# Five FFN units of a decoder trunk run on uncentred rows; row loads, page keys and query banks reordered

### Which function is being tuned?

```python
def _layer_norm(x, g, b):
    mu = xf.mean(-1, keepdims=True)
    var = jnp.square(xf - mu).mean(-1, keepdims=True)
    y = (xf - mu) * lax.rsqrt(var + LN_EPS) * g + b
def _swiglu(x, w_gate, w_up, w_down):
    return (jax.nn.silu(x @ w_gate) * (x @ w_up)) @ w_down
...
        x = _layer_norm(ALPHA * x + h, ln_g[l, 0], ln_b[l, 0])
        x = _layer_norm(ALPHA * x + _swiglu(x, w_gate[l], w_up[l], w_down[l]), ln_g[l, 1], ln_b[l, 1])
```

### What was edited?

Five gate and up units (EARLY) multiply z times the norm's gain instead of the normed rows, beside two extra columns with the gain and the bias themselves; the variance sums run after the second of them. By linearity the mean's part, the scale and the bias are put in afterwards on VectorE and ScalarE. The mean is first copied out as its own tile. In the first FFN the eight residual rows are requested behind operand blocks 21 to 33 instead of 17 to 31. In the query stage units 8 to 19 use other banks, the rotation comes three units later, and the page-key splits of pairs 1 to 3 come behind all query units; the second block of scores of head 0 comes ahead of the first page scores.

```diff
-KEPT_AT = {17 + 2 * t: t for t in range(8)}
+KEPT_AT = {q: t for t, q in enumerate((21, 22, 23, 24, 27, 29, 31, 33))}
...
-    return (4, 5, 6, 7, 2, 3, 1, 0)[n % 8]
+    return QUERY_UNIT_BANKS[n]
+QUERY_UNIT_BANKS = (4, 5, 6, 7, 2, 3, 1, 0, 2, 3, 1, 0, 4, 5, 6, 7, 3, 4, 5, 6)
...
-        before, number = order[n - 8]
+        before, number = order[max(m for m in range(n) if query_bank(m) == query_bank(n))]
...
-        if n == ROPE_UNITS:
+        if n == ROTATE_AT:
             swap(dve, k, (0, 1))
             rotate()
-        if n in KEYS_AT[0:2]:
-            keys_lo(dve, k, 1 + KEYS_AT.index(n))
-ROTATE_AT = 5
-KEYS_AT = (14, 17, 18)
+ROTATE_AT = 7
...
-        if n in KEYS_AT:
-            keys_hi(act, k, 1 + KEYS_AT.index(n))
+    for w in range(1, ROUND_PAIRS[1]):
+        keys_hi(act, k, w)
...
-            pe.wait_ge(s["ql_lo"], heads - 1)
+            pe.wait_ge(s["ql_lo"], heads)
             scores(it, 0)
+        if it < 2:
+            scores(it, 1)
         if it == 0:
             page_scores(0)
-        if it == 1:
-            scores(it, 1)
         if 0 <= h < heads:
             fill(h, 0)
         if it >= 2:
             turn_out(pe, k, it - 2)
-        if it < heads and it != 1:
+        if 2 <= it < heads:
             scores(it, 1)
...
-    for w in range(1 + len(KEYS_AT[0:2]), ROUND_PAIRS[1]):
+    for w in range(1, ROUND_PAIRS[1]):
         keys_lo(dve, k, w)
...
-    norm_sums(0)
-    for f in range(ff):
-        for name in ("gate", "up"):
-            unit(name, f, lambda c: k.xn[:, c, :],
-                 (lambda c: pe.wait_ge(*s.at("xn_in", c + 1))) if f == 0 and name == "gate" else None)
+    def scaled_chunk(c):
+        if c == 0:
+            pe.wait_ge(s["xg_cols"], 1)
+        if c == k.kc - 1:
+            mean(0, c)
+        pe.wait_ge(s["xg_in"], c + 1)
+    for name, f in EARLY:
+        unit(name, f, lambda c: k.xg[:, c, :], scaled_chunk if (name, f) == EARLY[0] else None)
+        if (name, f) == EARLY[1]:
+            variance(0)
+    for name, f in [(name, f) for f in range(ff) for name in ("gate", "up") if (name, f) not in EARLY]:
+        unit(name, f, lambda c: k.xn[:, c, :],
+             (lambda c: pe.wait_ge(*s.at("xn_in", c + 1))) if (name, f) == FIRST_NORMAL else None)
...
+EARLY = [("gate", 0), ("up", 0), ("gate", 1), ("up", 1), ("gate", 2)]
+FIRST_NORMAL = ("up", 2)
...
+        chain.link(dve.tensor_scalar(k.minus_mean, k.ps[:, STAT_BANKS[0], 0:NOWN], -1.0 / k.d, None, ALU.mult))
         for half in range(2):
             rows = slice(4 * half, 4 * half + 4)
-            mean = k.ps[:, STAT_BANKS[0], 0:NOWN].unsqueeze(1).to_broadcast([P, 4, NOWN])
-            dve.scalar_tensor_tensor(out=k.zc[:, rows, :], in0=mean, scalar=-1.0 / k.d, in1=k.z[:, rows, :],
-                                     op0=ALU.mult, op1=ALU.add).then_inc(s["centred"], 1)
+            mean = k.minus_mean.unsqueeze(1).to_broadcast([P, 4, NOWN])
+            dve.tensor_tensor(k.zc[:, rows, :], mean, k.z[:, rows, :], ALU.add).then_inc(s["centred"], 1)
+        if which == 0:
+            uncentre(0)
+            uncentre(1)
...
+    def uncentre(e):
+        name, f = EARLY[e]
+        dve.wait_ge(s["early_cols"], e + 1)
+        dve.scalar_tensor_tensor(out=k.early[:, e, :], in0=k.minus_mean, scalar=k.early_cols[:, e, 0:1],
+                                 in1=k.ps[:, tail_no(k, name, f) % ROW_BANKS, 0:NOWN], op0=ALU.mult, op1=ALU.add).then_inc(s["uncentred"], 1)
+    def scale_early(e):
+        dve.wait_ge(s["uncentred"], e + 1)
+        dve.tensor_tensor(k.early[:, e, :], k.early[:, e, :], k.t_scale, ALU.mult).then_inc(s["early_scaled"], 1)
...
+    for e in range(2, len(EARLY)):
+        uncentre(e)
+    for e in range(len(EARLY)):
+        scale_early(e)
     for f in range(k.ff // P):
+        if ("up", f) in EARLY:
+            e = EARLY.index(("up", f))
+            dve.wait_ge(*s.at("t_silu", f + 1))
+            dve.wait_ge(s["early_scaled"], e + 1)
+            dve.scalar_tensor_tensor(out=k.h_t[:, f, :], in0=k.early[:, e, :], scalar=k.early_cols[:, e, 1:2],
+                                     in1=k.g_silu[:, f % 4, :], op0=ALU.add, op1=ALU.mult).then_inc(s["hidden"], 1)
+            continue
...
+    def early_cols(e):
+        name, f = EARLY[e]
+        wait_unit(act, k, name, f)
+        act.activation(k.early_cols[:, e, :], k.ps[:, tail_no(k, name, f) % ROW_BANKS, NOWN:NOWN + 2], ACT.Copy).then_inc(s["early_cols"], 1)
+    gain, _ = gain_cols(k, 0)
+    for d in range(k.kc):
+        act.wait_ge(*s.at("z_done", d + 1))
+        act.activation(k.xg[:, d, 0:NOWN], k.z[:, d, :], ACT.Copy, scale=gain[:, d:d + 1]).then_inc(s["xg_in"], 1)
     norm(0)
+    for e in range(3, len(EARLY)):
+        early_cols(e)
     for f in range(k.ff // P):
+        if ("gate", f) in EARLY:
+            e = EARLY.index(("gate", f))
+            act.wait_ge(s["early_scaled"], e + 1)
+            act.wait_ge(s["early_cols"], e + 1)
+            act.activation(k.g_silu[:, f % 4, :], k.early[:, e, :], ACT.Silu, bias=k.early_cols[:, e, 1:2]).then_inc(s["t_silu"], 1)
+            continue
```

More of the change, by code:

```diff
@@ L3061, in unit @@
             wait_taken(pe, k, at - ROW_BANKS)
-        raw_unit(pe, k, name, n, row_bank(k, at), moving, before_chunk, True, stop)
+        raw_unit(pe, k, name, n, early_bank(k, at) if (name, n) in EARLY else row_bank(k, at), moving, before_chunk, True, stop)
     def mean(which, d):
@@ L3069, in mean, with variance @@
             mm.then_inc(s["mean_done"], 1)
-    def norm_sums(which):
-        mean(which, k.kc - 1)
+    def variance(which):
         for d in range(k.kc):
@@ L3108, in tail_pe, with early_bank @@
     mean(1, k.kc - 2)
-    norm_sums(1)
+    mean(1, k.kc - 1)
+    variance(1)
+EARLY = [("gate", 0), ("up", 0), ("gate", 1), ("up", 1), ("gate", 2)]
+FIRST_NORMAL = ("up", 2)
+def early_bank(k, at):
+    return k.ps[:, at % ROW_BANKS, 0:NOWN + 2]
 def row_bank(k, at):
@@ L3118, in wait_taken @@
     name, n = tail_order(k)[at]
+    if (name, n) in EARLY:
+        eng.wait_ge(k.s["uncentred"], EARLY.index((name, n)) + 1)
+        return
     sem, count = {"wv": ("o_t_in", n + 1), "wo": ("z_done", n + 1), "gate": ("t_silu", n + 1), "up": ("hidden", n + 1),
@@ L3187, in norm @@
                                      op0=ALU.mult, op1=ALU.mult).then_inc(s["scaled"], 1)
+    def uncentre(e):
[6 more added lines that the diff above has]
+        dve.tensor_tensor(k.early[:, e, :], k.early[:, e, :], k.t_scale, ALU.mult).then_inc(s["early_scaled"], 1)
     for h in range(k.heads):
         dve.tensor_copy(k.o_t[:, h, :], taken("wv", h)).then_inc(s["o_t_in"], 1)
+    dve.tensor_copy(k.xg[:, :, NOWN:NOWN + 2], k.cols[:, 0:16].rearrange("p (w d) -> p d w", w=2)).then_inc(s["xg_cols"], 1)
     for d in range(k.kc):
@@ L3212, in norm @@
             act.activation(k.sq[:, rows, :], k.zc[:, rows, :], ACT.Square).then_inc(s["square_done"], 1)
+            if which == 0 and half == 0:
+                early_cols(0)
+        if which == 0:
+            early_cols(1)
         act.wait_ge(s["var_done"], which + 1)
@@ L3215, in norm @@
            .then_inc(s["var_root"], 1)
+        if which == 0:
+            early_cols(2)
         _, bias = gain_cols(k, which)
@@ L3468, in late_map @@
     k.h_t = f(plain, k.ff // P, NOWN)
+    k.xg, k.early, k.minus_mean, k.early_cols = f(14608, k.kc, NOWN + 2), f(0, len(EARLY), NOWN), f(704, NOWN), f(840, len(EARLY), 2)
 CORES = 8
```

### What did one profiled run look like?

The page is one execution under the profiler, slowest core; times in us unless marked ns, Lnnn a source line. Parts: engine busy times, 40 slices in busy tenths (PEclk is TensorE's granted clock), DMA queues, the critical chain, the costliest instruction groups (busy, mean ns, idle before and its releaser), DMA issues.

```text
span 1118.2 us, 18545 instructions; the slowest of 8 cores (1106.1 to 1118.2 us)
## 1 busy us (share of the span) xinstructions
PE 1071.9 (96%) x7622; PEld 1000.2 (89%) x7622; DVE 683.0 (61%) x1108; ACT 364.9 (33%) x582; POOL 251.4 (22%) x254
## 2 busy tenths in 40 slices
PE   9999999999999999999989999999997999989995
PEld 7988999999999999999767887777886899889995
DVE  2898967757656666665654677589766776220002
ACT  2443423223222232223253334333354665120001
POOL 0573114242232232323000000000565320000000
PEclk9999999999999999999999999999998999989999
DMA  8342066376366357348699869750246631769860
GB/s 257 94 144 83 1 198 190 91 211 178 85 172 190 95 149 214 102 120 235 187 271 304 251 163 259 185 132 1 79 133 211 210 111 57 257 213 293 294 224 20
DMA packets 105317, 186.20 MB, mean 167 GB/s; under 512 B 8641, under 2 KB 58329, under 8 KB 102410
## 3 DMA queue, kind: packets, MB, share of 16 engines
q1 hardware_dynamic: 102674, 174.54, 52.4%
q0 software_dynamic: 2560, 10.49, 3.0%
HBM read 147.21 MB, written 38.34 MB: 166 GB/s over the span
## 4 chain that ended last, share of the span: by engine, by line
PE 74%; DVE 15%; issue 3%; DMA 3%; ACT 2%; POOL 1%; SPq 0%; ACTq 0%; DVEq 0%; POOLq 0%
PE ps L213 18%; PE ps L215 18%; PE ps L214 18%; PE ps L2350 13%; DVE split L206 5%; DMA plain<-w_down 3%; ACT split L201 1%; DVE plain L1149 1%; PE ps L221 1%; DVE late L206 1%; DVE plain L296 1%; PE ps L2646 1%; DVE plain L279 1%; PE ps L226 1%; POOL plain L1880 1%
## 5 line engine op out<-in xcount | busy, mean ns | idle before, releaser
L213 PE MATMUL ps<-split 128*128 128x262 f32 (+6 forms) x1652 | 512.0, 310 | 9.8 <-DVE split L206 5.5
L215 PE MATMUL ps<-split 128*128 128x262 f32 (+6 forms) x1652 | 509.1, 308 | 0.0
L214 PE MATMUL ps<-split 128*128 128x262 f32 (+6 forms) x1652 | 508.1, 308 | 0.0
L213 PEld LDWEIGHTS ps<-split 128*128 128x128 f32 x1652 | 312.4, 189 | 27.5 <-DVE split L206 7.3
L214 PEld LDWEIGHTS ps<-split 128*128 128x128 f32 x1652 | 312.0, 189 | 12.7
L215 PEld LDWEIGHTS ps<-split 128*128 128x128 f32 x1652 | 311.5, 189 | 13.1
L201 ACT ACTIVATE split<-plain 128x1024 fp32r<-128x1024 f32 (+5 forms) x176 | 173.6, 996 | 327.8 <-POOL plain L1114 71.2
L206 DVE TENSOR_TENSOR split<-plain,split 128x1024 fp32r<-128x1024 f32 (+4 forms) x175 | 211.3, 1218 | 89.9 <-ACT split L201 88.6
L2350 PE MATMUL ps<-late,late 128*128 128x130 f32 x1288 | 150.2, 277 | 4.4 <-issue 3.9
L2350 PEld LDWEIGHTS ps<-late,late 128*128 128x128 f32 x1288 | 147.9, 193 | 5.1 <-issue 4.2
L1110 POOL TENSOR_TENSOR plain<-plain 128x512 f32<-128x512 f32 x20 | 27.0, 1349 | 198.2 <-DMA plain<-w_gate 117.6
(11 more groups left out here) (240 smaller groups left out, 1180.9 us busy)
## 6 DMA issues: line engine op xcount, KB each, us to landing
late<-in_stream SPq DMA_DIRECT2D x86, 512.0 KB, 5.1
plain<-h_ops SPq DMA_DIRECT2D x77, 256.0 KB, 5.2
plain<-w_gate SPq DMA_DIRECT2D x22, 512.0 KB, 6.9
plain<-w_up SPq DMA_DIRECT2D x22, 512.0 KB, 5.9
h_ops<-plain SPq DMA_DIRECT2D x11, 1024.0 KB, 10.6
plain<-w_down SPq DMA_DIRECT2D x11, 1024.0 KB, 14.7
d_ops<-plain SPq DMA_DIRECT2D x11, 1024.0 KB, 13.0
plain<-d_ops SPq DMA_DIRECT2D x44, 256.0 KB, 5.5
```

What stands on the lines that cost most here:

```text
L213: pe.matmul(out, still[0], moving[0], start=start, stop=False)
L214: pe.matmul(out, still[0], moving[1], start=False, stop=False)
L215: return pe.matmul(out, still[1], moving[0], start=False, stop=stop)
```

### What were the times without the change?

| | before |
|---|---|
| three runs, us | 1129.98, 1129.33, 1123.07 (median 1129.33) |
| profiled execution, us | 1120.0; span of its slowest core (core 0) 1118.2, of the others 1106.1 to 1113.9 |
| TensorE busy, us (share) | 1071.9 (96%) |
| VectorE, ScalarE, GpSimd busy, us | 683.0, 364.9, 251.4 |
| mean granted TensorE clock, cores 0 to 7 | 0.987 to 0.994 of 2.4 GHz |
| chain that ended last | TensorE 74%, VectorE 15%, issue 3%, DMA 3% |

### Did it help?

New time over old: 0.9918, so faster.

The kernel takes 1118.87 us (median of 10 runs) against 1130.1 us before (median of 10): the ratio is 0.9918, with a 95% interval of 0.9895 to 0.9942, so between 6.6 and 11.9 us are gained. The ratio leaves out the slow runs, so it is not the quotient of the two medians, which hold every run.

What follows compares the result with a forecast made beforehand. The prediction saw TensorE held up around the norm by waits and a halved clock, and at attention's start by gathered pages. Sum: 1129.3 - 8.7 (norm) - 1.5 (query stage) = 1119 us, range 1113 to 1126.

Steps and rivals of the forecast that it cites:

- The hole and its size: Around the first of the last two norms: TensorE loses 9.8 us; five units placed there gain about 8.7 us.
- The 1 us kept back for a wait on the squares: At that norm: squares still need the mean, two subtractions and two squares, against some 1.7 us of covering work; 1 us left.
- The clock's share: Behind the norm's gap: of 9.8 us lost, 5.6 us are waits, the rest a granted clock of 0.50.
- The weights: Around that norm: DMA engines are 0.97 busy already, but the slot ring has filled ahead; the gain holds if weights come.
- The query stage: At the start of attention: without interleaved key conversion, a second score block fills TensorE's 2.66 us wait; 1.5 us gained.
- The residual rows: In the first FFN: requesting these rows behind later operands counts as nothing, since TensorE is covered there.
- rows that reach VectorE late: In the first FFN, DMA share 0.94: strongest way to a slower kernel; 15 us less the 10 gained gives 1134 us.

### Why the prediction came out right, and where its terms were off

The main cause of the measured outcome is the hole in TensorE's work around the norm, which the five early units fill, and it is shown. With the five early units alone the kernel took 1112.33 us against 1119.23 us, a ratio of 0.9929 (0.9898 to 0.9959), and the stretch from the first mean step to the fourth hidden tile fell from 37.6 us on the median core to 29.0 us on every core. The whole change has 0.9918 (0.9895 to 0.9942).

- **The hole and its size.** The prediction said that TensorE lost time around the norm to waits and to the slow clock behind them, and that five units of useful work would win back 8.7 us. The mechanism held, and the stretch shrank by 8.6 us on the median core (by 8.0 us against the 37.0 us that two other kernels with the same norm took). But its terms did not each hold. It put the loss on core 0 at 9.8 us, with 92 records in 10 us; a window also counts the records that straddle its edges (one of 50 us has 449 and not 460), and a unit of 16 records takes 1.79 us, so the 157 records of the hole need 17.6 us and not 17.1, and the loss was 26.9 - 17.6 = 9.3 us (that core's stretch was 38.2 us, 9.2 above 29.0). The 1 us kept back for a wait on the squares was not needed: no wait is left there, because 18 records, 2.19 us, run between the mean and the variance sums. The two errors go against each other, and 8.7 us is 0.5 us short for the core it was read from; that it meets the median core is luck.
- **The clock's share.** The prediction took the part that is no wait, 4.2 us of the 9.8, for the clock; this term was too large. On that core the granted clock was 0.50 from 978 to 986, and the better record rate leaves 9.3 - 5.6 = 3.7 us there. On the median core it is less: with the hole filled by matmuls that nobody uses, the granted clock stayed at 1.00 and the stretch took 35.7 us on all eight cores, 1.9 us less than before (1.3 us less than the 37.0 us). The other 6.7 us, down to 29.0, come only from useful work in the hole. The Trainium skill says in "TensorE: Matmul & The Clock Gate", Part 1: The HAM clock gate, that the array's throttled clock is the default and that activity releases it; by that rule matmuls without use would do as well for the clock, and the trace agrees: 38 records in 4 us behind the filled hole, 17 in 3.47 us behind the empty one on the same core of before.
- **The weights.** The prediction let the weights keep up, although the DMA share was already 0.97 in the steady tail. They did: 302 to 380 GB/s from 964 to 980 us, and no wait of TensorE there.
- **The query stage.** This step failed. The prediction counted 1.5 us there, from TensorE's 2.66 us of idling ahead of the page scores on core 0. With the query part alone the ratio was 1.0016 (0.9982 to 1.0050), and the stretch from the first query unit to the first turned probabilities took 54.0 us on the median core against 53.0 us before. The size of the wait was one core's: the seven others idled at most 1.4 us there, and the 24 cores of three more executions with the same query stage at most 1.8 us. And the block of scores that fills it had covered another wait: with it moved, at most 0.3 us is left ahead of the page scores, and 1.0 us appears on every core ahead of head 1's scores, for VectorE's maximum over the page scores. The query units' own waits stayed: 3.0 to 4.4 us a core before, 3.0 to 4.9 us with the query part. What each of the four moves does alone was not tried.
- **The residual rows.** The prediction counted nothing for them, and named rows that reach VectorE late as the way to a slower kernel, 1134 us. With the rows alone the ratio was 0.9982 (0.9957 to 1.0007): late rows are excluded, nothing and a small gain are not told apart.

So 8.7 + 1.5 = 10.2 us were forecast, and about 9.3 us were measured by the ratio (0.82% of 1130.1 us), of which the norm stretch holds 8.0 to 8.6 us. That the median lies at 1119 us as predicted is in part luck, since 1.5 us of the sum was not found: the interval runs from 6.6 to 11.9 us, and what part a lowered clock (0.969 or less on average on the slowest core, in every run of the kernel after) has in the two medians is open.

### What carries over to other kernels?

When one engine waits for a reduction over its own output, look for a linear part of the next stage that can start on the raw rows and be corrected afterwards on engines that are idle: five units of 1.79 us filled a hole of about 9 us, and the corrections ran beside TensorE. Count what the hole costs as waits plus slow records, and take both from several cores, since the slowest core of one profile may show a wait that the others do not have. Before work is moved to fill one wait, see what it covers where it stands: here a block of scores filled a wait of 1.1 us on five of eight cores and opened one of 1.0 us on all of them.

### What did the runs show of the hardware?

Around the norm the granted clock fell where TensorE idled, and not where it had something to do. With the hole empty, each of 24 cores (the kernel before and the experiments on the query stage and the residual rows) had a stretch at 0.50; with the hole filled, by useful units or by matmuls that nobody uses, none of 24 had (two of these ran at 0.81).

At the same share of busy time the DMA engines of one core moved different amounts: in the kernel after, core 2 had 304 GB/s from 956 to 960 us and 380 GB/s from 972 to 976 us, both at a share of 1.03, and the steady tail of before had shown 305 GB/s at 0.97. A DMA share near 1 in one stretch was thus no ceiling of bytes for another. What set the difference was not tried.
